# One down block of each expert job fetched as 112 and twice 8 partitions

## The edit

In each job the first down block that lies in the ring in one piece is fetched in three transfers: partitions 0 to 111, then 112 to 119, then 120 to 127. All three raise the block's semaphore by 16, and the count that TensorE waits for is raised to match. The bytes, their places in the ring and the order of the blocks stay.

```diff
--- before.py
+++ after.py
@@ -68,6 +68,8 @@
 XW = [2048, 1536]
 ROWS = 4
 UP_TAIL = 3
+FULL_ROWS = 112
+FEW_ROWS = 8
 
 
 
@@ -155,6 +157,11 @@
     return pieces, freed_by
 
 
+def plan_thin(job, pieces):
+
+    return [next(o for o, step in enumerate(job) if step[0] == "d" and len(pieces[j][o]) == 1) for j in range(len(pieces))]
+
+
 def plan_spare(job):
 
     pieces, freed_by = plan_ring(job, 1, straddle=False)
@@ -204,6 +211,7 @@
     JOB = plan_job()
     PIECES, FREED_BY = plan_ring(JOB, E)
     SPARE_PIECES, SPARE_FREED_BY = plan_spare(JOB)
+    THIN = plan_thin(JOB, PIECES)
     UNIT_BLOCKS = 6
     MIX_BLOCKS = len(ORDER)
     FFN_BLOCKS = UNITS * UNIT_BLOCKS
@@ -514,11 +522,19 @@
             a, b = expert_pieces(j, o)[0]
             return (a + n) % RING
 
+        def thin_rows(o, j):
+
+            return list(range(FULL_ROWS, P, FEW_ROWS)) if isinstance(j, int) and THIN[j] == o else []
+
+        def transfers(j, o):
+
+            return len(PIECES[j][o]) + len(thin_rows(o, j))
+
         def expert_in(j, o):
 
             if isinstance(j, int) and j < E:
-                return 16 * sum(len(PIECES[i][o]) for i in range(j + 1))
-            return j * 16 + 16 * (sum(len(PIECES[i][o]) for i in range(E)) - (E - 1))
+                return 16 * sum(transfers(i, o) for i in range(j + 1))
+            return j * 16 + 16 * (sum(transfers(i, o) for i in range(E)) - (E - 1))
 
         def before_experts(lo, hi):
 
@@ -693,9 +709,13 @@
                         sp.wait_ge(groups_full, needs[1])
                 else:
                     sp.wait_ge(expert_used, expert_done(*FREED_BY[j][o]))
-                at = 0
+                at, few = 0, thin_rows(o, j)
+                many = slice(0, few[0] if few else P)
                 for lo, hi in expert_pieces(j, o):
-                    sp.dma_start(ring[:, lo:hi], expert_source(e, o)[:, at:at + hi - lo]).then_inc(expert_landed[o], 16)
+                    sp.dma_start(ring[many, lo:hi], expert_source(e, o)[many, at:at + hi - lo]).then_inc(expert_landed[o], 16)
+                    for p in few:
+                        rows = slice(p, p + FEW_ROWS)
+                        sp.dma_start(ring[rows, lo:hi], expert_source(e, o)[rows, at:at + hi - lo]).then_inc(expert_landed[o], 16)
                     at += hi - lo
 
             def opening_needs(o):
```

## What the kernel has to compute

```python
D_MODEL = 1024
D_FF = (7 * D_MODEL) // 2          # 3584
N_EXPERTS, TOP_K = 8, 2

def swiglu(h, w_gu, w_down):
    g, u = jnp.split(h @ w_gu, 2, axis=-1)
    return (jax.nn.silu(g) * u) @ w_down

def moe_ffn(h, router_w, w_gu, w_down):
    logits = (h @ router_w).astype(jnp.float32)
    top_val, top_idx = lax.top_k(logits, TOP_K)
    top_w = jax.nn.softmax(top_val, axis=-1)
    gate = jnp.sum(jax.nn.one_hot(top_idx, N_EXPERTS, dtype=jnp.float32) * top_w[..., None], axis=-2)
    gate = gate.astype(h.dtype)
    out = jnp.zeros_like(h)
    for e in range(N_EXPERTS):
        out = out + gate[..., e:e + 1] * swiglu(h, w_gu[e], w_down[e])
    return out
```

## Where the time went without the edit

| | |
|---|---|
| median of three runs | 1842.59 us (1842.49 to 1843.52) |
| span of the profiled execution | 1841.0 us |
| PE busy | 1789.6 us (97%) |
| DVE, ACT, POOL busy | 805.5, 578.6, 60.0 us |
| chain that ended last | PE 87%, DMA 11%, DVE 1% |
| queue of SyncE's transfers | 524.66 MB, 74.7% of sixteen engines' span |
| rate in the first half, and with the experts | about 140 to 195, and 425 to 427 GB/s |
| expert transfers | 1792 KB (gate, up) x118 and 2048 KB (down) x56, and some pieces |

### Its profile

How to read it: one execution, slowest core, us unless ns; L and a number is a source line. 1 busy time by engine, 2 the same in 40 slices (tenths; PEclk the granted TensorE clock), 3 DMA queues, 4 the chain that set the end, 5 groups by cost and what they waited for, 6 DMA issues and landing times.

```text
span 1841.0 us, 29816 instructions
## 1 busy us (share of the span) xinstructions
PE 1789.6 (97%) x13056; PEld 1101.3 (60%) x13056; DVE 805.5 (44%) x1132; ACT 578.6 (31%) x786; POOL 60.0 (3%) x160
## 2 busy tenths in 40 slices
PE   8999999999999999999999999999999999899987
PEld 7888788888888888778888433333323333233322
DVE  7877777655555677776773310101011010101002
ACT  6566654554434445674453100000000000000001
POOL 5300000000000021000000000000000000000000
PEclk9999999999999999999999999999999999999999
DMA  8445555455555554456556999999999999999996
GB/s 292 157 159 160 160 183 183 147 173 187 188 195 190 168 181 161 137 163 192 174 191 242 427 394 416 426 425 426 426 426 425 425 426 425 427 425 426 425 426 265
DMA packets 128513, 526.87 MB, mean 286 GB/s; under 512 B 7608, under 2 KB 31744, under 8 KB 104832
## 3 DMA queue, kind: packets, MB, share of 16 engines
q1 hardware_dynamic: 127856, 524.66, 74.7%
q10 hardware_dynamic: 528, 0.29, 0.1%
HBM read 523.88 MB, written 1.05 MB: 285 GB/s over the span
## 4 chain that ended last, share of the span: by engine, by line
PE 87%; DMA 11%; DVE 1%; ACT 0%; issue 0%; SPq 0%; DVEq 0%; ACTq 0%
PE bank L2708 22%; PE bank L2245 14%; PE bank L2247 14%; PE bank L2246 14%; DMA ring<-in_moe_w_gu 9%; PE bank L2749 7%; PE bank L2637 3%; PE bank L2756 3%; PE bank L2293 2%; DMA ring<-in_moe_w_down 2%; PE bank L2635 2%; PE bank L2810 1%; PE bank L2311 1%; PE bank L2333 1%; PE bank L2796 1%; PE bank L2661 0%
## 5 line engine op out<-in xcount | busy, mean ns | idle before, releaser
L2708 PE MATMUL bank<-ring,o_buf 128*32 128x512 f32 (+2 forms) x5320 | 493.2, 529 | 23.9 <-DMA ring<-in_moe_w_gu 23.9
L2245 PE MATMUL bank<-w_hi,stat 128*128 128x512 f32 (+1 forms) x1168 | 458.1, 392 | 0.0
L2247 PE MATMUL bank<-w_hi,stat 128*128 128x512 f32 (+1 forms) x1168 | 453.0, 388 | 0.0
L2246 PE MATMUL bank<-low_in_place,stat 128*128 128x512 f32 (+1 forms) x1168 | 452.9, 388 | 0.0
L1386 DVE TENSOR_TENSOR low_in_place<-raw,w_hi 128x2048 fp32r<-128x2048 f32 (+1 forms) x161 | 368.3, 2289 | 132.2 <-ACT w_hi L912 131.5
L2708 PEld LDWEIGHTS bank<-ring,o_buf 128*32 128x32 f32 x5320 | 170.6, 110 | 347.4 <-issue 302.7
L912 ACT ACTIVATE w_hi<-raw 128x2048 fp32r<-128x2048 f32 (+1 forms) x161 | 305.7, 1904 | 218.4 <-DMA raw<-in_dense_w_gu 60.2
L2245 PEld LDWEIGHTS bank<-w_hi,stat 128*128 128x128 f32 x1168 | 219.6, 188 | 50.0 <-issue 5.2
L2247 PEld LDWEIGHTS bank<-w_hi,stat 128*128 128x128 f32 x1168 | 219.5, 188 | 45.1
L2246 PEld LDWEIGHTS bank<-low_in_place,stat 128*128 128x128 f32 x1168 | 219.7, 188 | 42.6
L1949 DVE TENSOR_TENSOR heads_t<-bank,heads_t 128x512 f32<-128x512 f32 (+1 forms) x32 | 18.4, 616 | 344.1 <-PE bank L2708 344.1
(11 more groups left out here) (346 smaller groups left out, 1293.0 us busy)
## 6 DMA issues: line engine op xcount, KB each, us to landing
ring<-in_moe_w_gu SPq DMA_DIRECT2D x118, 1792.0 KB, 31.3
ring<-in_moe_w_down SPq DMA_DIRECT2D x56, 2048.0 KB, 32.2
raw<-in_w_in SPq DMA_DIRECT2D x55, 1024.0 KB, 5.0
raw<-in_dense_w_gu SPq DMA_DIRECT2D x28, 1024.0 KB, 5.2
raw<-in_w_xkv SPq DMA_DIRECT2D x16, 1024.0 KB, 5.2
raw<-in_dense_w_down SPq DMA_DIRECT2D x14, 1024.0 KB, 5.0
raw<-in_w_branch SPq DMA_DIRECT2D x8, 1024.0 KB, 5.0
raw<-in_w_branch SPq DMA_DIRECT2D x16, 512.0 KB, 6.3
```

Of the source, the lines that this page charges most:

```text
L2245: pe.matmul(dst, x_hi, wh, start=start, stop=False)
L2246: pe.matmul(dst, x_hi, wl, start=False, stop=False)
L2247: return pe.matmul(dst, x_lo, wh, start=False, stop=stop)
L2708: ins = pe.matmul(dst[rows_of(q), cols], x_t[:, g, k, :], w[:, q, :, :], start=(k == 0), stop=(k == KD - 1))
```

## On the chip

The kernel now needs 6.2% more time.

The changed kernel takes 1956.27 us (1954.36 to 1966.13, five runs) against 1843.52 us (1842.49 to 1844.04, five runs): a ratio of 1.0623, 95% interval 1.0612 to 1.0634. It is slower by 112.8 us, about 14 us for each of the eight jobs. The prediction was 1837.8 us.

The account below looks back on a forecast made before the run. The prediction took the expert stage to be bound by weight transfers, with half the engines lagging at the end. Relieving the late half by 8 x 0.60 = 4.8 us gave 1842.6 - 4.8 = 1837.8 us, range 1836.0 to 1844.0.

Parts of the forecast that it names:

- transfers bound the stage: Expert stage: weight transfers bind it; from 1200 to 1800 us the sixteen engines' packets fill 100.2% of the span.
- the end follows from a landing: Kernel's end: the last down block is under way for 29.02 us, with only 3.69 us of matmuls behind it.
- a row of 16 KB was priced at 0.60 us wherever it goes: Down blocks: one 16 KB row takes an engine 0.60 us at 27.3 GB/s.
- The sum: Eight jobs: half the engines lose 4.8 us, half gain as much; 1842.6 - 4.8 = 1837.8 us.
- the whole effect in the two transfers of 8 rows: Cut block: each 8-row transfer gives eight engines one packet; those have nine rows, the others seven, instead of eight.
- theory 1: From the experiments: engines slow one another in something shared in writing into SBUF, once a block's 128 partitions are cut.
- The strongest way to the other side: Small transfers land on the eight late engines, the lag doubles: 1847.4 us; slower as a whole had chance 0.21.
- the half of the engines that was late anyway: Kernel's end: eight engines still working at 27.3 GB/s each for some 10 us after the others are done.
- the early half: Kernel's end: eight engines done early; with the extra rows there, the lag of 10.3 us shrinks to about 0.7 us.
- neither case: Small transfers' extra rows all on the early eight engines (1837.8 us) or all on the late eight (1847.4 us).
- The count of rows per engine: Cut blocks: nine rows on eight engines, seven on the others, which was to save 4.8 us over eight jobs.

## Looking back

### Why the prediction was wrong

The main cause: while the cut block is written into SBUF, most of all its part in partitions 0 to 111, the engines' packets take about twice as long, and the rate falls to about half, from 426 to some 220 GB/s. That holds not only for the cut block but for the blocks under way beside it: in the fourth job 6.0 MB pass in the slow 27 us, and the cut block has 2.1 MB. It takes 6.8 us in the first job and 18.8 us in the last, about 107 us in the eight jobs, of the 112.8 us that the kernel lost (ratio 1.0623, interval 1.0612 to 1.0634). With the same transfers written to HBM the kernel took 1846.56 us.

- **What held: transfers bound the stage.** The prediction said that the expert stage hangs on its weight transfers, and that the end follows from a landing with 3.69 us of matmuls behind it. The last landing came 113.3 us later, the matmuls behind it still took 3.69 us, and the whole loss is there.

- **The step that failed: a row of 16 KB was priced at 0.60 us wherever it goes.** The sum counted rows per engine (nine, seven, eight) at 27.3 GB/s each and took the engines as independent. Every weight row that it had seen in the expert stage belonged to a transfer of 128 partitions, where the price held (0.61 us). In the slow stretch of the fourth job a row of 16 KB took 1.17 us at the median. From 1200 to 1800 us the profile showed a mean of 374 instead of 426 GB/s at a DMA share of 100.3%: the engines always had packets, and the packets took longer.

- **It is the destination.** With the same three transfers written to HBM instead of SBUF the kernel took 1846.56 us, and the stretches at half rate were gone. The reads from HBM, the small transfers as such and the uneven load are all in that kernel, so together they explain some 4 us.

- **It isn't the small transfers.** The prediction saw the whole effect in the two transfers of 8 rows. With the 112 rows fetched alone and the other 16 left out the kernel still took 1922.38 us, 80.0 us more than before with 2.1 MB less to move; with the 16 rows in one transfer instead of two it took 1942.23 us.

- **Fewer than 128 partitions needn't cost; it depends on which.** With two transfers of 64 partitions, 0 to 63 and 64 to 127, the kernel took 1930.64 us and ran near 218 GB/s for some 21 us of the fourth job; that is the rate of eight engines at 27.3 GB/s. With partitions 32 to 95 alone in one transfer it took 1826.19 us, without any such stretch. Partitions 0 to 63 alone weren't run, so the step from two transfers to one isn't parted from the place; that a single transfer can cost, the 112 rows alone show. The blocks in two transfers of 64 partitions have 32 landings each, those in one transfer, of 128, 112 or 64 partitions, sixteen: by the landings all sixteen engines take part in each of these transfers. How the rows of 64 or 112 partitions are dealt out to the engines no run shows, so that engines hinder one another, as theory 1 supposes, is inferred from which cuts cost and which don't.

- **The strongest way to the other side had the sign, but not the size or the mechanism.** It had the small transfers land on the half of the engines that was late anyway, for 1847.4 us; the forecast had them on the early half. With the same three transfers written to HBM instead of SBUF, 1846.56 us were measured, and the last landing came 3.6 us later than before. By the landings of the last block neither case held: the early eight engines and the late eight were both split, so that some of each seem to have carried the extra rows, and two late engines that end at 1829.4 and 1829.8 us, instead of 1826.1 at the latest, are enough for the loss. The count of rows per engine thus goes the other way than forecast, and it is 4 us of 113.

- **The range.** 1836.0 to 1844.0 us didn't hold the 1847.4 us that the prediction itself named, though it gave 0.21 to slower. The range and that rival alike held only outcomes in which packets keep their rate. The even 425 to 427 GB/s of the profile before were read as a property of the engines; they were a property of engines together with the shape of the transfers, and no row tested that.

- **What stays open.** The stretch lasts 18 us in the first job and about 46 us, with breaks, in the last. It grows with the spread between the engines: with only the last job's block cut (1858.22 us, 14.8 us more than before), the landings of a block ahead of it lay 11.4 us apart and the stretch lost 14.1 us. That is between the fourth and the fifth job of the changed kernel (8.8 and 12.4 us apart, 13.2 and 14.8 us lost), and less than its last job (21.5 us apart, 18.8 us lost). Why a wider spread costs more isn't shown; that cut and whole blocks then collide for longer would fit. Nor is it shown which engine writes which partitions of the 112.

### What to carry to other kernels

Where a stage keeps the DMA engines busy all the time, as here at 426 GB/s and 100.2% of the span, this case says to leave the 128 partitions of a load in one transfer. To split it, split the columns: the blocks of the kernel before that run over the ring's end are cut that way, and its rate never fell below 401 GB/s in the slices of 3 us between 1300 and 1420 us. Here the DMA share stayed at 100.3% while the rate fell from 426 to 374 GB/s: the packets took longer, 1.17 instead of 0.61 us for a row of 16 KB in the slow stretch of the fourth job, and the destination's partitions were the reason; adding up rows per engine didn't show it.

### What the runs showed of the hardware

One transfer of 112 partitions slows transfers that it has nothing to do with: fetched alone, without the last 16 rows, it brought the whole queue to 201 to 281 GB/s for 18 us of the fourth job, where it moves only 1.8 MB itself, about 4 us at 426 GB/s. A transfer of half of the partitions can go without any stretch at half rate (32 to 95, 1826.19 us), and a block in two halves can run at half rate (0 to 63 and 64 to 127, 1930.64 us). And the price of such a transfer grows with the spread between the engines that it meets: 6.8 us in the first job, 18.8 us in the last.
